# Piece splits ahead of the last tiles' norm, and the first projection block by block

## The diff under test

Four things are altered. At the start, the means of n0 are taken one tile ahead of the scaling, and the turn of the gains' rows goes behind tile 1. The split of the first weight piece, four quarters on both engines, is interleaved with the blocks of n0, and the first two projections (units ki and qi0) are multiplied together, block by block, as quarters and blocks come. At the ends of the first two perceptrons (n2, n4) both engines split the piece after next ahead of the squares, means and scaling of tiles 2 and 3. In the values behind n2, tiles 2 and 3 are turned after three of the four parts of phase 0, and in nq behind n4 all four feature blocks (two pieces) are multiplied in phase 0, by halves of 256 tokens.

```diff
--- before.py
+++ after.py
@@ -183,6 +183,9 @@
             BANKS[tag] = BANKS[source][4:] + BANKS[source][:4]
         NORMS = {"n1": ("out0", "mlp_norm_g", 0), "n2": ("mlp0", "mix_norm_g", 8), "n3": ("out1", "mlp_norm_g", 8),
                  "n4": ("mlp1", "norm_mix_2", 0), "n5": ("out2", "norm_mlp_2", 0)}
+
+
+        SOON = ("n2", "n4")
 
         def region(at, shape):
             n = int(np.prod(shape[1:]))
@@ -340,7 +343,7 @@
             b = SPLITS.index(key) % 2
             return WH[b][:, 0:kts * ncols], WL[b][:, 0:kts * ncols]
 
-        def take(pe, key):
+        def take(pe, key, waits=True):
 
             kts, ncols, _, raw = SPEC[key]
             if Signal.counting:
@@ -357,7 +360,8 @@
             if raw:
                 pe.wait_ge(*piece_in[stage_no(key)].at(key))
                 return stage_of(key).rearrange("p (k n) -> p k n", n=ncols)
-            pe.wait_ge(*v_lo.at(key))
+            if waits:
+                pe.wait_ge(*v_lo.at(key))
             return [x.rearrange("p (k n) -> p k n", n=ncols) for x in halves_of(key)]
 
         at_split = {}
@@ -465,7 +469,7 @@
                 return uMh[:, k, 0:n], uMl[:, k, 0:n]
             return uTh[:, k, t0:t0 + n], uTl[:, k, t0:t0 + n]
 
-        def fm(pe, outp, w, c0, tag, n0=0, n=T):
+        def fm(pe, outp, w, c0, tag=None, n0=0, n=T):
 
             wh, wl = w
             for k in range(KT):
@@ -492,21 +496,22 @@
 
         def pe_norm(pe):
             pe.wait_ge(*ident_in.at("ident"))
-            pe.wait_ge(*rows_in.at("rows"))
-            pe.transpose(bank[7][:, 384:384 + NROWS], rows[:, :], ident[0:NROWS, 0:NROWS]).then_inc(*p_turn.next("cols"))
+
             def turn(i, k):
                 t = pe.transpose(bank[k][:, i * 128:(i + 1) * 128], xs[i][:, k * 128:(k + 1) * 128], ident)
                 if i == NT - 1:
                     t.then_inc(*p_turn.next(("n0", k)))
 
             for i in range(NT):
+                if i == 2:
+                    pe.wait_ge(*rows_in.at("rows"))
+                    pe.transpose(bank[7][:, 384:384 + NROWS], rows[:, :], ident[0:NROWS, 0:NROWS]).then_inc(*p_turn.next("cols"))
                 pe.wait_ge(*v_norm.at(("n0", "x", i)))
-                for k in range(KT if i > 1 else KT - 1):
+                for k in range(KT - 1 if i >= 2 else KT):
                     turn(i, k)
-                if i == 1:
-                    pe.wait_ge(*v_misc.at("cols"))
-                    turn(0, KT - 1)
-                    turn(1, KT - 1)
+            pe.wait_ge(*v_misc.at("cols"))
+            turn(2, KT - 1)
+            turn(3, KT - 1)
             yield
 
         def act_squares(act):
@@ -520,23 +525,30 @@
         def act_norm(act):
             act.wait_ge(*v_misc.at("cols"))
             for k in range(KT):
+                if k % 2:
+                    split_part("act", TAKES[0], k // 2, 4)
                 act.wait_ge(*p_turn.at(("n0", k)))
                 act.activation(uTh[:, k, 0:T], bank[k], ACT.Copy, scale=col("mix_norm_g", k)).then_inc(*a_part.next(("n0", k)))
             yield
 
         def dve_norm(dve):
-            for i in range(NT):
+            def mean(i):
                 dve.wait_ge(*a_sq.at(("n0", i)))
                 dve.tensor_scalar(nrm[:, i, 4:5], nrm[:, i, 0:1], 1.0 / D, EPS, ALU.mult, ALU.add).then_inc(
                     *v_norm.next(("n0", "ms", i)))
-                if i == 1:
+
+            mean(0)
+            for i in range(NT):
+                if i + 1 < NT:
+                    mean(i + 1)
+                else:
                     dve.wait_ge(*p_turn.at("cols"))
                     dve.tensor_copy(cols[:, 0:NROWS], bank[7][:, 384:384 + NROWS]).then_inc(*v_misc.next("cols"))
                 dve.wait_ge(*g_pow.at(("n0", i)))
                 dve.tensor_scalar(xs[i], h[:, i, :], nrm[:, i, 5:6], None, ALU.mult).then_inc(*v_norm.next(("n0", "x", i)))
-            for x in range(4):
-                split_part("dve", TAKES[0], x, 4)
             for k in range(KT):
+                if k % 2:
+                    split_part("dve", TAKES[0], k // 2, 4)
                 dve.wait_ge(*a_part.at(("n0", k)))
                 dve.scalar_tensor_tensor(out=uTl[:, k, 0:T], in0=bank[k], scalar=col("mix_norm_g", k),
                                          in1=uTh[:, k, 0:T].bitcast(F32), op0=ALU.mult, op1=ALU.subtract).then_inc(
@@ -668,6 +680,8 @@
             split("act", tag + (1, 1))
             if norm in NORMS:
                 act_parts(act, norm, 0)
+            if norm in SOON:
+                split("act", tag + (1, 1), 2)
             squares(1, 2)
             squares(1, 3)
             split("act", tag + (1, 1), 2)
@@ -734,8 +748,12 @@
             add(1, 2)
             if norm in NORMS:
                 dve_parts(dve, norm, 0)
+            if norm in SOON:
+                add(1, 3)
+                split("dve", tag + (1, 1), 2)
             mean(2)
-            add(1, 3)
+            if norm not in SOON:
+                add(1, 3)
             scaled(2)
             mean(3)
             scaled(3)
@@ -1061,6 +1079,26 @@
             def buf(self, n):
                 return P[(self.p0 + n) % 5][:, 0:T]
 
+        def pe_first_two(pe, r):
+
+            key = r.units[0][1]
+            w = take(pe, key, False)
+
+            def part(u, k):
+                s = slice(u * 128, (u + 1) * 128)
+                return products(pe, bank[u], [(w[0][:, k, s], w[1][:, k, s], *tokens(k, 0, T))], k == 0, k == KT - 1)
+
+            for k in range(KT):
+                pe.wait_ge(*v_part.at((r.src, k)))
+                if k % 2 == 0:
+                    pe.wait_ge(*v_lo.at((key, k // 2)))
+                t = part(0, k)
+                if k == KT - 1:
+                    t.then_inc(*p_mm.next(("rope", r.units[0][0])))
+                if k:
+                    part(1, k - 1)
+            part(1, KT - 1).then_inc(*p_mm.next(("rope", r.units[1][0]), ("free", key)))
+
         def pe_rope(pe, r, hook=None):
             w = None
             for n in range(len(r.units) + 2):
@@ -1074,13 +1112,15 @@
                     else:
                         pe.wait_ge(*rope_in.at("rot"))
                     pe.matmul(bank[3 + m % 2], rotm, r.buf(m), start=True, stop=True).then_inc(*p_rot.next(r.units[m][0]))
-                if n < len(r.units):
+                if r.src and n == 0:
+                    pe_first_two(pe, r)
+                elif n < len(r.units) and (n > 1 or not r.src):
                     name, key, part, _, _ = r.units[n]
                     if part == 0:
                         w = take(pe, key)
                     if n >= 3:
                         pe.wait_ge(*a_rope.at(r.units[n - 3][0]))
-                    t = fm(pe, bank[n % 3], w, part * 128, r.src if n == 0 else None)
+                    t = fm(pe, bank[n % 3], w, part * 128)
                     t.then_inc(*p_mm.next(("rope", name), *([("free", key)] if part else [])))
                     if hook:
                         hook(pe, n)
@@ -1807,9 +1847,6 @@
         def pe_values(pe):
             w = {}
             for ph in range(2):
-                if ph:
-                    pe_turned(pe, "n2", 2)
-                    pe_turned(pe, "n2", 3)
                 for k0 in (0, 4):
                     if ph == 0:
                         w[k0] = take(pe, ("dv", 0, k0))
@@ -1817,6 +1854,9 @@
                         for k in range(k0, k0 + 4):
                             pe.wait_ge(*v_part.at(("n2", ph, k)))
                         t = tm(pe, bank[DV_BANKS[0][i]], w[k0], i * 128, 128, 512, k0)
+                        if k0 and i == 0:
+                            pe_turned(pe, "n2", 2)
+                            pe_turned(pe, "n2", 3)
                         names = [("dv", 0, i)] if k0 else []
                         if i == NT - 1:
                             names.append(("free", ("dv", 0, k0)))
@@ -2311,14 +2351,25 @@
         NQ_BANKS, NK_BANKS = BANKS["mlp1"][4:], BANKS["mlp1"][:4]
 
         def pe_nq(pe):
-            w = take(pe, ("nq", 0))
-            for f, t in enumerate(pe_first(pe, "n4", w, NQ_BANKS)):
-                t.then_inc(*p_mm.next(("nq", f), *([("free", ("nq", 0))] if f else [])))
-            yield
-            w = take(pe, ("nq", 1))
-            for f in (2, 3):
-                t = fm(pe, bank[NQ_BANKS[f]], w, f % 2 * 128, None)
-                t.then_inc(*p_mm.next(("nq", f), *([("free", ("nq", 1))] if f == 3 else [])))
+
+            w = []
+            for ph in range(2):
+                if ph:
+                    pe_turned(pe, "n4", 2)
+                    pe_turned(pe, "n4", 3)
+                for f in range(4):
+                    if not ph:
+                        if f % 2 == 0:
+                            w.append(take(pe, ("nq", f // 2)))
+                        pe.wait_ge(*v_add.at((("mlp1", "down", 3), 1, f)))
+                    wh, wl = w[f // 2]
+                    s = slice(f % 2 * 128, f % 2 * 128 + 128)
```

(8 more changed lines are left out.)

## The computation

```python
def rms_norm(x, g):
    y = xf * lax.rsqrt(jnp.mean(xf * xf, axis=-1, keepdims=True) + NORM_EPS)
    return (y * g.astype(jnp.float32)).astype(x.dtype)

def sq_relu_mlp(h, w_up, w_down):
    u = jnp.einsum('btd,df->btf', h, w_up)
    return jnp.einsum('btf,fd->btd', jnp.square(jax.nn.relu(u)), w_down)

for layer in range(DEPTH):                        # first_block, DEPTH = 2
    u = rms_norm(h, mix_norm_g[layer])
    h = h + mixer(u, ...)                         # even, then diff_mixer
    h = h + sq_relu_mlp(rms_norm(h, mlp_norm_g[layer]), mlp_w_up[layer], mlp_w_down[layer])
return rms_norm(h, final_norm_g)
...
a = rms_norm_2(h, norm_mix[l])                    # second_block
(q_na, k_na, v_na, ...) = split_cols_2(a @ w_in[l])
```

## The kernel as it stood

| | us |
|---|---|
| median of 3 runs | 2178.8 |
| lowest, highest | 2175.61, 2184.22 |
| the profiled execution's own time | 2177.89 |
| its span in the profile | 2175.7 |
| PE busy | 2110.3 (97%) |
| DVE busy | 1356.9 (62%) |
| ACT busy | 920.5 (42%) |
| TensorE's mean granted clock | 0.993 |

### One profiled run, no edit

One profiled execution on the slowest core, in us unless ns is written; L12 is line 12 of the kernel. 1 busy time (PEld: TensorE's weight loads), 2 busy tenths in 40 slices (PEclk: granted clock), 3 DMA queues, 4 the chain that ended last, 5 costly groups with the idle time before them and its releaser, 6 DMA issues.

```text
span 2175.7 us, 27098 instructions
## 1 busy us (share of the span) xinstructions
PE 2110.3 (97%) x10767; PEld 1671.1 (77%) x10771; DVE 1356.9 (62%) x2004; ACT 920.5 (42%) x1494; POOL 220.0 (10%) x212
## 2 busy tenths in 40 slices
PE   7999999999999999899999999999999999999998
PEld 6766568888887767688888888666878768888887
DVE  4888746867834367757687554356645435778753
ACT  3235545454443244445445442234423324544542
POOL 2210000000000011100000002020345320000000
PEclk9999999999999999999999999999999999999999
DMA  6420113223232321123333323131121213233231
GB/s 182 122 59 20 21 40 108 83 100 123 85 103 81 97 59 39 39 88 112 101 97 109 105 78 114 58 92 40 58 59 40 91 64 107 97 116 97 97 99 76
DMA packets 163511, 182.64 MB, mean 84 GB/s; under 512 B 19701, under 2 KB 123562, under 8 KB 163386
## 3 DMA queue, kind: packets, MB, share of 16 engines
q1 hardware_dynamic: 160736, 174.00, 25.5%
q0 software_dynamic: 2320, 6.80, 1.2%
q10 hardware_dynamic: 330, 0.12, 0.0%
HBM read 177.75 MB, written 2.17 MB: 83 GB/s over the span
## 4 chain that ended last, share of the span: by engine, by line
PE 85%; DVE 10%; ACT 2%; issue 2%; DMA 1%; SPq 0%; POOL 0%; POOLq 0%; ACTq 0%; DVEq 0%
PE banks L459 71%; PE banks L2849 3%; DVE wl L394 2%; ACT wh L390 1%; PE banks L2968 1%; PE banks L1568 1%; DVE big L1252 1%; PE banks L1604 1%; DVE uTl L642 1%; PE banks L1488 1%; DVE sm L1515 1%; DVE big L1558 1%; DVE m L1250 1%; PE banks L2108 1%; PE banks L2046 1%
## 5 line engine op out<-in xcount | busy, mean ns | idle before, releaser
L459 PE MATMUL banks<-uTh,wh 128*128 128x512 f32 (+1 forms) x1408 | 551.9, 392 | 11.3 <-ACT p L1981 3.6
L459 PE MATMUL banks<-uTh,wl 128*128 128x512 f32 (+1 forms) x1408 | 537.7, 382 | 0.0
L459 PE MATMUL banks<-uTl,wh 128*128 128x512 f32 (+1 forms) x1408 | 537.4, 382 | 0.0
L459 PE MATMUL banks<-wh,hTr 128*128 128x512 f32 x1552 | 488.2, 392 | 0.3 <-DVE hTr L2168 0.3
L394 DVE TENSOR_TENSOR wl<-stg,wh 128x2048 fp32r<-128x2048 f32 x133 | 307.3, 2311 | 224.5 <-ACT wh L390 223.8
L459 PEld LDWEIGHTS banks<-wh,hTr 128*128 128x128 f32 x1552 | 291.9, 188 | 64.3 <-DVE wl L394 2.4
L390 ACT ACTIVATE wh<-stg 128x2048 fp32r<-128x2048 f32 x133 | 252.9, 1902 | 194.5 <-PE banks L459 175.4
L459 PEld LDWEIGHTS banks<-uTh,wh 128*128 128x128 f32 x1408 | 267.1, 190 | 65.6 <-issue 9.5
L459 PEld LDWEIGHTS banks<-uTh,wl 128*128 128x128 f32 x1408 | 266.8, 189 | 51.5
L459 PEld LDWEIGHTS banks<-uTl,wh 128*128 128x128 f32 x1408 | 267.4, 190 | 49.7 <-issue 2.4
L459 PE MATMUL banks<-wl,hTr 128*128 128x512 f32 x776 | 302.7, 390 | 0.0
(11 more groups left out here) (383 smaller groups left out, 2789.8 us busy)
## 6 DMA issues: line engine op xcount, KB each, us to landing
stg<-mlp_w_up SPq DMA_DIRECT2D x32, 1024.0 KB, 5.3
stg<-mlp_w_down SPq DMA_DIRECT2D x26, 1024.0 KB, 5.3
stg<-w_in SPq DMA_DIRECT2D x20, 1024.0 KB, 5.3
stg<-w_up SPq DMA_DIRECT2D x16, 1024.0 KB, 5.3
stg<-w_down SPq DMA_DIRECT2D x13, 1024.0 KB, 5.2
stg<-odd_w_in SPq DMA_DIRECT2D x16, 512.0 KB, 4.7
big<-mlp_w_down SPq DMA_DIRECT2D x6, 1024.0 KB, 7.5
big<-even_cmp_w SPq DMA_DIRECT2D x4, 1024.0 KB, 5.6
```

What stands on the lines that cost most here:

```text
L459: t = pe.matmul(outp, x, y, start=(start and k == 0 and m == 0), stop=(stop and k == n - 1 and m == 2))
```

## Measured

| | before | after |
|---|---|---|
| median, us | 2179.24 (8 runs) | 2169.65 (8 runs) |
| lowest, highest, us | 2175.61, 2184.36 | 2166.88, 2173.41 |
| span of the profiled execution, us | 2175.7 | 2165.6 |
| PE busy in it, us | 2110.3 | 2108.2 |

The account below looks back on a forecast made before the run. TensorE was taken to bound the kernel in all three places, busy for 97% of the span. Terms of -1.6, -3.0 and -2.0 us sum to -6.6 us; with little taken off for what is given back, 2173 us, range 2166 to 2180.

Parts of the forecast that it names:

- what is given back: Stages behind the three places: mostly bound by TensorE, so little was taken off the 6.6 us sum.
- The term without the clock: Behind the second perceptron: waits of 1.84 and 1.50 us go but for about 0.4 us; net -2.0 us.
- a wait of 0.3 us for a weight piece: Behind the second perceptron: the next piece's low half costs 0.3 us.
- narrower products: Behind the second perceptron: 96 products of 256 columns for 48 of 512 add 0.6 us.
- The term that was too large: At the start: first product at 15.5 us for 17.62, third and fourth tile scaled about 1 us earlier; net -1.6 us.
- a rotation that waits: At the start: both first units end together, so the first rotation waits some 0.4 us for ScalarE's copy.
- The term that was nearly right: Behind the first perceptron: waits of 1.50 and 1.70 us both go, scaled tiles come just in time; net -3.0 us.
- The forecast's strongest way to a slower time: In-order queues give back more than the waits: 4 us lost at first and third places, 3 us won between; 2184 us.

Follow-up runs that it names:

- the first experiments: Four kernels run together beside the kernel before: second perceptron's end alone (0.9984), useless products in its waits (1.0002), first perceptron's end alone (0.9981), start alone (0.9990).
- all six experiments: The first experiments, plus the changed kernel with the second perceptron's end put back (0.9981) and with 28 identity transposes ahead of n0 (0.9958).

## Looking back

### Why the time came out below the forecast

**The outcome.** The change made the kernel 9.6 us faster (ratio 0.9956). It removes short waits of TensorE, which is busy for 97% of the span, at three places, and the gains add up: alone they measured ratios of 0.9984 (second perceptron's end), 0.9981 (first perceptron's end) and 0.9990 (start), whose product is 0.9955. The forecast's terms added up to 6.6 us less, and it said 2173 us, 5.8 us less, to leave something for what is given back; the measured 2169.65 us lies inside its range. The direction and the mechanism, waits of TensorE that go, were right. Of the sum's three terms, 1.6, 3.0 and 2.0 us, the first was too large, the second a little too small, and the third left out TensorE's clock.

**The term without the clock: behind the second perceptron.** The forecast had 2.0 us: two waits of 1.84 and 1.50 us go but for 0.4 us, a wait of 0.3 us for a weight piece comes, and narrower products cost 0.6 us. The waits did so: 0.43 us is left, the 0.3 us did not come. But in the three traces that have this part the stage gained 4.9 us on the trace of the kernel before. The missing step is TensorE's clock. In the four traces in which the waits stand (the kernel before, those with the start or the first perceptron's end changed alone, and the one with only the second's put back) 3.4 to 6.8 us at a granted clock of 0.50 come right behind them; in the four in which TensorE is kept busy there the clock is 1.00. With useless products in the waits, which left every wait for data as it was, the work behind them came 2.5 us earlier. Against that trace the sum then closes: 1.84 + 1.50 - 0.43 - 0.6 + 2.5 = 4.8 us for the 4.9 measured.

Against the other traces it does not. Some 50 us behind these waits TensorE waits 0.93 us more, in all eight traces alike, and the half clock may fall there as well:

| kernel | half clock right behind the waits, us | near 1355 us | lead won from 1280 to 1380 us |
|---|---|---|---|
| before | 6.8 | 3.4 | 0 |
| first perceptron's end alone | 6.8 | 3.4 | 0.05 |
| start alone | 3.4 | none | 2.9 |
| second perceptron's end put back | 3.4 | none | 3.0 |
| useless products in the waits | none | 3.4 | 2.5 |
| second perceptron's end alone | none | 3.4 | 5.1 |
| the whole change | none | 3.4 | 5.0 |
| the whole change, TensorE kept busy early | none | 3.4 | 4.9 |

The first two rows and the next two differ by 3 us with the same waits. Measured against the first two, this part is worth 5 us; against the next two, some 2, which is what the forecast had from the waits alone, and the useless products are worth nothing.

The Trainium skill, "TensorE: Matmul & The Clock Gate", section "What's actually happening", describes the clock thus: "the default state is throttled, and activity releases the throttle." The traces agree: 0.50 behind 3.3 us of idle time, 1.00 where it was filled.

**How much of the gain is clock.** A trace is one execution; the mean granted clock of every run is on record too. It was 0.9932 over the 32 runs of the kernel before that stood beside the first experiments and 0.9929 over the 18 beside the second, 0.9934 over 11 with the useless products, 0.9935 over 11 with the second perceptron's end alone, 0.9925 over 12 with it put back and 0.9948 over 8 of the whole change. Taking the rest of the clock times the span as the time lost, an estimate, the useless products won back 0.3 us (within 0.8) and the second perceptron's end alone 0.7 us (within 1.2), where the trace of before promised 2.5. This agrees with the medians: the useless products gained nothing (2180.01 us, ratio 1.0002, 0.9993 to 1.0011), and the part alone 3.5 us (1.5 to 5.2), of which the waits account for 2.3. So filling the waits takes the half clock away from right behind them in every trace, but over many executions little is won by it. Either it comes back elsewhere, or the kernel with the waits has less of it than the trace of before shows; which of the two is open.

For the whole change, against all 50 runs of the kernel before, the same estimate gives 3.6 us won from the clock (within 2), which leaves 6.0 of the 9.6 for the waits; the traces have 1.05 + 3.7 + 2.3 = 7 us for them. Nothing shows where in the program these 3.6 us arise, and the five runs with TensorE kept busy early in addition show only 1.0 (within 4). With the second perceptron's end put back the kernel took 2175.37 us, 5.4 us more by the ratios (within about 3); the waits are 2.3 of it, and where the rest lies is open.

Near 1465 us the trace with the useless products lost 4.5 us: VectorE's two scalings took 2.52 us for 0.90, and half clock followed. The same happened in all six experiments and in neither of the traces before and after. That explains differences between the traces; that it explains any median is not shown.

**The term that was too large: the start.** The forecast put the first product at 15.5 us instead of 17.62, because a quarter of the weight piece and one block are enough for it and the last two tiles are scaled about 1 us earlier, and took off 0.4 us for a rotation that waits. That makes 1.7 us, and it was put down as 1.6. The first product came at 16.73 us, nothing was lost at the rotation, and about 1 us was won (0.87 us at 40 us, 1.05 from 250 us on); alone the part took 2177.93 us, 2.2 us less (0.2 to 4.1). The step that failed was the scaling of the last tile: the third came 1.0 us earlier, but the last moved only from 13.32 to 13.16 us. TensorE's transposes, to which the forecast gave no time, were the limit. Sixteen of them took 3.65 us, 421 ns each at the median for 272 ns later in the program. They stand ahead of the turn of the gains' rows, for whose copy the scaling waits. With TensorE kept busy from 5.06 us on, the same sixteen took 1.91 us, 273 ns each at the median, the turn came at 11.30 instead of 12.57 us, and the first product at 15.45 us. That this is the time that had been forecast is luck: the forecast did not have this step. The throttled default that the Trainium skill names in "TensorE: Matmul & The Clock Gate", "What's actually happening", agrees with these 3.65 and 1.91 us, though the granted clock is on record only from 14.04 us (7.93 us) on.

A second thing held the first product, and nobody tried it. It last waits for the low half of the first quarter of the weights, which VectorE makes from 15.90 to 16.58 us. Both engines take that quarter behind the first block, although ScalarE had sat idle for 3.75 us until 14.51 us and the piece had landed by about 13.6 us, if as in the kernel before. With the quarter first the product might come some 0.6 us earlier, an estimate: the first block's low half, the next thing waited for, ended at 15.98 us for the quarter's 16.58.

**The term that was nearly right: behind the first perceptron.** The forecast was that both waits, 1.50 and 1.70 us, go and the tiles are scaled just in time, 3.0 us. Both went and 3.7 us were won; alone the part took 2175.91 us, 4.1 us less (2.0 to 6.3). About 0.25 us more than the idle time came with each wait. Products of 512 columns last 0.39 us but start 0.23 us apart, so the 0.16 us by which the last one ahead of a wait outlasts the next one's start are lost too (as much for transposes, which last 0.27 us and start 0.11 us apart), and the second product behind the wait starts 0.31 to 0.34 us after the first.

**What did not happen.** The forecast's strongest way to a slower time was that the last quarter of the first piece, split some 4 us later, delays the next load, and that the moved splits delay the last tiles. The quarter was split later (21.65 us), and the products behind it kept their lead of 0.87 us to 40 us; the stages behind took back none of the start's gain.

### What to carry to other kernels

Where TensorE waits a few us for a norm, order the queues of the other engines by what it needs next, and give it products to do between the turns and their first use. Read the granted clock in the stretch behind a wait as well as the wait: here 3.3 us of idle time were followed by up to 6.8 us at half speed. But do not count that stretch as won from one trace: look whether it comes back farther on, and compare the mean granted clock over many runs, which rose by only 0.0002 when the waits were filled. Before crediting a trace's difference to a change, match the two traces and look whether the lead was made where the change acts: two of the steps here lay where both programs are the same.

### What the runs showed of the hardware

- Transposes that come after a first idle stretch took 418 to 421 ns at the median until about 14 us; with 28 transposes of the identity ahead of them they took 273 ns from 9.6 us on. The view of stretches says a clock of 1.00 for both, as the record of the clock begins only at 14.04 us (at 7.93 us in the kernel with the 28): early on the durations tell, and not that column.
- GpSimd and VectorE held each other up. When GpSimd's addition (128x896, 2.1 to 2.5 us) began ahead of the second of two scalings of 128x528, the pair took 2.51 to 2.72 us for 0.90: the scaling that was next took 2.1 to 2.3 us instead of 0.49, one that was already running was not touched. When the addition began behind the second, the pair took 0.90. The Trainium skill, "SBUF — State Buffer", section "🔬 SBUF: two separate sides", says that GpSimd shares a pair of ports with VectorE's instructions in a 2-port mode or with two SBUF inputs, and that whichever starts first "gets the pair for the whole instruction; the other fully blocks". The traces agree: with GpSimd busy until 1466.64 us the blocked scaling ended at 1466.92 and the pair at 1467.34 us.
- TensorE's longer wait for that pair (2.7 us for 1.1) was followed by half clock in all six traces that had it, and in neither of the two that had not.
- The same wait does not always bring the lower clock: one of 0.93 us near 1355 us, alike in all eight traces, had 3.4 us at a granted clock of 0.50 beside it in six and none in two.
